# Index scores of the sparse attention: two heads' matmuls issued together, the query weight applied by ScalarE

## What was changed

Per pair of score units TensorE waits for both PSUM banks ahead of the first matmul, and then issues both heads' matmuls, which read different groups of 32 rows. ScalarE follows each relu with a second activation that multiplies by the query's weight (for head 0 straight into `score`, otherwise in place in `rel`). GpSimd has one addition for each unit of heads 1 to 3 and nothing for head 0; a `rel` buffer comes free with that addition. VectorE's selection waits for the additions.

```diff
+def adds_before(u):
+    return (H - 1) * (u // H) + max(0, u % H - 1)
 ...
 # GpSimd
-                            pool.wait_ge(S("p_copied"), use(t, "score", v) + 1)
-                            r, sc = rel[0:n, u % 2, 0:w], score[0:n, t % 2, k0:k0 + w]
-                            if h == 0:
-                                pool.wait_ge(S("lm_ready"), H * (t - 1))
-                            ins = G.tensor_scalar(r if h else sc, r, zw[0:n, t % 2, h:h + 1], None, ALU.mult)
                             if h:
-                                step(ins)
-                                ins = G.tensor_tensor(sc, sc, r, ALU.add)
-                            ins.then_inc(S("rel_used"), 1)
-                            pool.wait_ge(S("rel_used"), u + 1)
+                                pool.wait_ge(S("rel_weighed"), u + 1)
+                                sc = score[0:n, t % 2, k0:k0 + w]
+                                G.tensor_tensor(sc, sc, rel[0:n, u % 2, 0:w], ALU.add).then_inc(S("rel_added"), 1)
+                                pool.wait_ge(S("rel_added"), adds_before(u + 1))
 ...
 # ScalarE
-                            if u >= 2:
-                                act.wait_ge(S("rel_used"), u - 1)
-                            A.activation(rel[0:n, u % 2, 0:w], zbank(i)[0:n, 0:w], ACT.Relu, scale=DI ** -0.5).then_inc(S("p_copied"), 1)
+                            if adds_before(u - 1) > 0:
+                                act.wait_ge(S("rel_added"), adds_before(u - 1))
+                            r = rel[0:n, u % 2, 0:w]
+                            A.activation(r, zbank(i)[0:n, 0:w], ACT.Relu, scale=DI ** -0.5).then_inc(S("p_copied"), 1)
+                            act.wait_ge(S("p_copied"), i + 1)
+                            if h == 0:
+                                act.wait_ge(S("lm_ready"), H * (t - 1))
+                            A.activation(r if h else score[0:n, t % 2, k0:k0 + w], r, ACT.Copy,
+                                         scale=zw[0:n, t % 2, h:h + 1]).then_inc(S("rel_weighed"), 1)
 ...
 # VectorE, select
-                            dve.wait_ge(S("rel_used"), units_before(t + 1))
+                            dve.wait_ge(S("rel_added"), adds_before(units_before(t + 1)))
 ...
 # TensorE
-                            zb = bank(use(t, "score", v))
                             if v == 0:
                                 pe.wait_ge(S("p_copied"), use(t, "turn", 1) + 1)
+                            if h % 2 == 0:
+                                bank(use(t, "score", v + 1))
+                            zb = zbank(use(t, "score", v))
                             mmul(zb[0:n, 0:w], qiT[DI * h:DI * h + DI, 0:n], ki[DI * h:DI * h + DI, k0:k0 + w],
                                  start=True, stop=True).then_inc(S("p_ps"), 1)
```

## The program it belongs to

```python
rel = relu(einsum('bthd,bsd->bths', qi, ki) * D_I ** -0.5)       # 4 heads, D_I = 32
iscore = einsum('bth,bths->bts', wi * H_I ** -0.5, rel)          # weighted sum over the heads
iscore = where(admissible, iscore, -inf)
_, sel = top_k(iscore, topk)                                     # then attention over the selected keys
```

## The kernel as it stood

| | |
|---|---|
| time, median of 3 runs | 1322.46 us (1316.95 to 1322.91) |
| profiled execution | 1314.89 us, span 1313.2 us |
| TensorE matmul / weight load | busy 1127.3 us (86%) / 744.9 us (57%) |
| VectorE | 661.7 us (50%) |
| ScalarE | 405.6 us (31%) |
| GpSimd | 413.7 us (32%) |

### Its profile

The page is one execution under the profiler, slowest core; times in us unless marked ns, Lnnn a source line. Parts: engine busy times, 40 slices in busy tenths (PEclk is TensorE's granted clock), DMA queues, the critical chain, the costliest instruction groups (busy, mean ns, idle before and its releaser), DMA issues. The chain is left out here.

```text
span 1313.2 us, 16606 instructions
## 1 busy us (share of the span) xinstructions
PE 1127.3 (86%) x6003; PEld 744.9 (57%) x6003; DVE 661.7 (50%) x1922; ACT 405.6 (31%) x867; POOL 413.7 (32%) x444
## 2 busy tenths in 40 slices
PE   5799899999999999899799968859861799999950
PEld 2466465565565565575466447527430677788830
DVE  1013223686777887877878888873343000000006
ACT  1143431531531532441352244234110222212216
POOL 7112205315226215405613630310022333333216
PEclk9899899999999899899899968955755899999985
DMA  9986863763664554453455425330010899999845
GB/s 279 299 273 193 314 215 97 231 193 112 215 194 143 160 172 130 135 172 94 147 142 167 159 92 160 103 112 31 2 51 9 260 323 326 315 312 303 237 96 209
DMA packets 151653, 235.62 MB, mean 179 GB/s; under 512 B 22731, under 2 KB 125042, under 8 KB 151442
## 3 DMA queue, kind: packets, MB, share of 16 engines
q1 hardware_dynamic: 139266, 203.08, 48.8%
q0 software_dynamic: 10544, 31.06, 9.4%
q10 hardware_dynamic: 1760, 0.40, 0.1%
HBM read 206.97 MB, written 31.74 MB: 182 GB/s over the span
## 5 line engine op out<-in xcount | busy, mean ns | idle before, releaser
L1337 PE MATMUL bank_pair<-win,xT 128*128 128x384 f32 (+3 forms) x1024 | 388.2, 528 | 13.5 <-DMA win<-in_w_in 12.2
L1337 PEld LDWEIGHTS bank_pair<-win,xT 128*128 128x128 f32 x1024 | 194.3, 197 | 156.3 <-issue 67.6
L994 DVE TENSOR_SCALAR_CACHE_REDUCE mark<-score,found 128x512 uint16<-128x512 f32 (+4 forms) x155 | 156.3, 1009 | 3.2
L1456 PE MATMUL bank_pair<-w_out,yT 128*128 128x512 f32 x256 | 117.5, 613 | 0.0
L632 POOL TENSOR_TENSOR small<-small,pexp 128x4 f32<-128x4 f32 (+1 forms) x9 | 9.4, 1047 | 286.3 <-DVE small L1232 286.3
L1456 PEld LDWEIGHTS bank_pair<-w_out,yT 128*128 128x128 f32 x256 | 49.5, 197 | 63.2 <-issue 61.8
L1396 PE MATMUL bank_pair<-kT,qT 64*128 64x512 f32 (+3 forms) x96 | 51.0, 647 | 36.0 <-DVE small L1067 36.0
L1823 DVE TENSOR_TENSOR hT<-gate,bank_pair 128x160 f32<-128x160 f32 x32 | 10.3, 322 | 127.4 <-ACT gate L1781 127.4
L663 POOL TENSOR_SCALAR rel<-rel,zw 128x512 f32<-128x512 f32 (+4 forms) x33 | 48.2, 1461 | 41.5 <-ACT rel L786 39.4
L1724 POOL DMA_INDIRECT xg<-x_rows,id_h x32 | 29.4, 918 | 99.3 <-PE bank_pair L1843 92.5
L1422 PEld LDWEIGHTS bank_pair<-va,pT 128*128 128x128 f32 (+1 forms) x296 | 45.2, 220 | 24.4 <-ACT pT L689 12.0
(11 more groups left out here) (388 smaller groups left out, 2090.5 us busy)
## 6 DMA issues: line engine op xcount, KB each, us to landing
win<-in_w_in SPq DMA_DIRECT2D x90, 768.0 KB, 4.5
win<-in_w_in SPq DMA_DIRECT2D x18, 1024.0 KB, 5.7
win<-in_w_in SPq DMA_DIRECT2D x18, 840.0 KB, 5.0
win<-in_w_in SPq DMA_DIRECT2D x18, 800.0 KB, 4.4
wg<-in_w_exp_gate SPq DMA_DIRECT2D x12, 1024.0 KB, 17.3
wu<-in_w_exp_up SPq DMA_DIRECT2D x12, 1024.0 KB, 20.0
wd<-in_w_exp_down SPq DMA_DIRECT2D x12, 1024.0 KB, 18.9
x<-in_x_prompt SPq DMA_DIRECT2D x8, 512.0 KB, 6.4
```

Source lines behind the costliest of these rows:

```text
L994: step(TS(mark[0:n, 0:K], sc, least[0:n], None, ALU.is_ge, ALU.add, accum_out=count))
L1337: last = mmul(zb[0:n, 0:w], xT[:, kk, 0:n], win[:, i % NWIN, k, 0:w], start=(kk == 0), stop=(kk == KD - 1))
L1456: last = mmul(SC[0:n, 512 * c:512 * c + 512], yT[:, k, 0:n], w_out[:, k, 512 * c:512 * c + 512], start=(k == 0), stop=(k == KD - 1))
```

## A guess before measuring

TensorE and VectorE were taken to alternate as the bound, VectorE's selection holding TensorE at a round's end. 9 us gained less 4 us lost gave net 5 us: 1317.5 us, probably within 1308 to 1327 us.

## Timing with the edit

The kernel now needs 0.54% more time.

| | before | after |
|---|---|---|
| time, median of 20 runs each | 1319.97 us (1314.21 to 1323.6) | 1325.33 us (1319.81 to 1333.37) |
| ratio, with its 95% interval | | 1.0054 (1.0039 to 1.0069) |
| span of the profiled execution | 1313.2 us | 1322.3 us |
| ScalarE busy | 405.6 us | 430.4 us |
| GpSimd busy | 413.7 us | 350.1 us |

The kernel is slower by half a per cent; 1317.5 us was forecast, 0.4% less than the first measurement of before. GpSimd has lost 63.6 us of work and ScalarE has gained 24.8 us, as intended. Neither has shortened the kernel.

What follows compares the result with a forecast made beforehand.

Steps and rivals of the forecast that it cites:

- 9 us won on VectorE: VectorE, GpSimd's multiplications gone: 1.5 us back at a round's end, about 0.8 us in the slots before, in four rounds.
- 4 us lost on TensorE: Score pairs in slots 10 and 12, seven tiles: incomplete overlap of the heads costs 0.3 us on each of 14 pairs.
- The slower outcome that was foreseen: Slots 10 and 12: no overlap loses 0.71 us on 14 pairs, VectorE's gain absent, 1332 us; chance of slower 0.18.
- The condition set for it: End of a round: GpSimd's additions are done before VectorE's closing passes begin; the 1.5 us there rests on it.
- The two passes from which the term was worked out: VectorE, end of a round: 1.38 us over 896 scores beside GpSimd, and a closing pass of 2.03 us, both thought slowed.
- the pass of 0.75 us: VectorE, end of a round: a like pass over 1024 scores, taken as running alone, compared with 1.38 us beside GpSimd.
- ScalarE's extra passes fit into idle time: ScalarE: 44 extra passes of about 0.6 us each fit into an engine that is 31% busy.

## Afterwards

### Why the prediction was wrong

It forecast 1317.5 us, 5 us less than the time of before that was known then, as 9 us won on VectorE less 4 us lost on TensorE. The kernel took 1325.33 us, against 1319.97 us for the kernel before in the same rounds: 5 us more.

That lies within the stated 1308 to 1327 us, but the time moved the other way. The slower outcome that was foreseen, of two heads that do not overlap at all, is not what happened: they overlap fully.

**The main cause is the wait that the pairing brings: some 4.8 us on TensorE, while VectorE wins back only 2.6 of the 9 us forecast.** Both heads may start only when ScalarE has copied out the second bank, so TensorE idles 0.64 to 0.73 us ahead of a 128-query pair. Full overlap wins back only as much: the pair takes 1.13 us instead of 1.83. This is read from the traces; the rest of the loss, some 2.5 us, goes with a lower granted clock and is less certain.

- **Waits.** In slot 10 of a round, the first pair of scores, the small matmuls behind the scores used to run beside head 1; now they follow the late pair, and the next cut of the projection starts later: by 0.70 to 0.78 us in six rounds and by 0.1 to 0.3 us in the sample tile's, some 4.8 us in all. In slot 12, where a full-width matmul follows, nothing is lost: it starts 1.60 us behind the start of ScalarE's copy of the cut, before and after. In slot 14 another 0.4 to 0.7 us are lost and ahead of the routing 0.3 to 0.9 us, but TensorE waits 1.8 to 4.9 us for VectorE's selection right behind and these vanish in that wait.
- **Clock.** Over all executions whose clock is on record its mean fell from 0.8867 to 0.8844; in the profiles it is always one of the two levels, 2.4 GHz and 1.2 GHz. Across executions the time falls 1.09 us for each 0.001, so that is 2.5 us. Useless matmuls in the idle time ahead of each pair, which moved the later starts of the 128-query tiles by less than 0.1 us, raised the clock: the whole change came from 0.8844 to 0.8881, and the kernel with the pairing alone went from 0.8750 to 0.8828 and from 1.0111 to 1.0034 of before. So what TensorE does in these short times bears on its clock. It is not shown that they are what lowered it in the whole change: with the pairing undone there are none, and the clock was 0.8794. Nor did any run put the same useless work elsewhere on TensorE. The Trainium skill, TensorE: Matmul & The Clock Gate, section "A second HAM failure mode: psum-queue depth-cycling", tells of a kernel that cycles through PSUM banks, idles briefly between groups of matmuls, and whose clock swings between the two levels for it. The two fillings agree with that; the 0.8794 with the pairing undone is not explained by it.

**What the runs do not separate.** The pairing alone, put into the kernel before, took 1.0111 (1.0073 to 1.0148) of before, at a clock of 0.8750. ScalarE's and GpSimd's part alone took 1.0031 (1.0006 to 1.0056), at 0.8794. Both together took 1.0054 and, timed again, 1.0035, at 0.8844. The two losses do not add up, and the last step, from the second kernel to both together, makes only 2.6 us, give or take 2.8 us, with a higher clock. So the cost of the pairing is read from its waits; it does not follow from taking one kernel's time from another's.

Set against the forecast, step by step:

- **VectorE gets 9 us back, 1.5 us at the end of each of four rounds and 0.8 us in the slots before:** this term failed. The traces show 2.6 us in the four rounds together. The condition set for it, that the additions are done before the closing passes begin, did not hold: in the last round with eight score units two additions ran from 759.42 to 763.80 us, amid closing passes from 757.15 to 768.37 us. The two passes from which the term was worked out did become faster, from 1.38 to 0.68 us and from 2.03 to 1.15 us. But they had begun beside a product of the mLSTM and beside an addition, both of which GpSimd still does, at other times. And the pass of 0.75 us that was taken for one without GpSimd beside it had one of its operations beside it too, from 763.63 us. A third pass, beside an addition, rose from 0.70 to 1.27 us, and the slots before gave nothing: the closing stretch is shorter by 3.2 us (35.3 instead of 38.5 us from the first of those passes to the next selection), the part ahead of it longer by 0.5. The Trainium skill, GPSIMD Engine Reference, section "8. Key points", says that GpSimd shares its access to SBUF with VectorE; the passes above agree in kind.
- **"On TensorE I expect nothing from the pairing", with 4 us set aside for an incomplete overlap of the heads, 0.3 us a pair in slots 10 and 12:** the size is near the 4.8 us by luck. The heads overlap fully; what is lost is the overlap with the small matmuls, in slot 10 alone. The Trainium skill, TensorE: Matmul & The Clock Gate, section "Part 3: Packing small matmuls", says that matmuls on different row groups run at the same time. The trace agrees: the pair takes 1.13 us, as long as head 1 alone took before. It shows too that the kernel before made use of that already, with small matmuls beside head 1.
- **ScalarE's extra passes fit into idle time:** nearly right. They take 0.72 us of 512 columns, and 0.6 was expected. They add to the delay ahead of the routing, and VectorE's wait hides it.
- **The clock:** missing from the sum, some 2.5 us.

The terms as measured: 4.8 us of waits, less 2.6 us on VectorE, plus 2.5 us of clock, make 4.7 us. The means of all executions differ by 5.3 us; at equal clock, by two parallel lines through the executions, they differ by 2.8 us, where the waits give 2.2. That this comes out is in part luck, for the same working fails elsewhere. At equal clock, with the same 1.09 us for each 0.001, the kernel with the pairing undone is 5 us faster than before, the one with the pairing alone 2 us slower, and the two with the idle time filled 1 us (pairing alone) and 5 us (whole change) slower; the waits in their profiles would give 3 us faster, 5, 4 and 1 us slower. So the split between waits and clock is good to some 3 us only.

Left open: why the clock fell to 0.8794 when the multiplication was moved to ScalarE without pairing, which leaves no idle time ahead of a pair and shortens VectorE's stretches by 2.8 us. In its profile the clock was low through most of the first 70 us of the sample tile's round (0.65 against 0.79), and the pairing alone shows the same there (0.62). Nor is it settled whether the first scores' later start, 201.0 against 196.1 us in the profiles, is chance.

### What to carry to other kernels

Before two small matmuls are issued together, look at what each of them waits for. If the second one's buffer comes free late, the first one was filling that wait, and pairing only moves its time into an idle gap; and see what already ran beside the second. Before slowness is put down to a neighbour that the change removes, look up in the trace which instruction ran beside. What TensorE does in a gap of 0.7 us can change the time even if the work behind it starts no later: read the granted clock of many executions beside the time, since one profile can show the opposite of the mean.

### What was not expected of the hardware

- Filling 22 idle gaps of some 0.7 us with discarded matmuls made the kernel with the pairing alone faster, from 1.0111 of before (6 executions) to 1.0034 (12 executions), and raised the mean granted clock from 0.8750 to 0.8828.
- On GpSimd the multiplication of 128x512 by a column, one tensor read, took 1.56 us, longer than the addition of two such tensors, 1.26 us. On ScalarE the relu out of PSUM took 0.60 us and the multiplication out of SBUF 0.72 us.
